# First block of a two-block transformer: turned rows, head turns and first loads put at other places

### What does this kernel compute?

```python
h = layer_norm(x, emb_ln_g, emb_ln_b)
for l in range(DEPTH):                       # DEPTH = 2
    mix = hybrid_mixer(h, w_in[l], ...)      # the change acts here and on the first norm
    h = layer_norm(ALPHA * h + mix, ...)
    h = layer_norm(ALPHA * h + memory_cross_attention(h, mem, ...), ...)
    h = layer_norm(ALPHA * h + (swiglu if l == 0 else moe_swiglu)(h, ...), ...)

# hybrid_mixer: z = h @ w_in; queries, keys, values and gate logits are slices of z
# 4 neighborhood heads (with a bias), 8 grouped heads, 4 latent heads: 16 in all
merged = (gates[:, :, 0] * (ya @ w_proj_a) + gates[:, :, 1] * (yb @ w_proj_b)
          + gates[:, :, 2] * (yc @ w_proj_c))
return merged @ w_out
```

### What was edited?

Five things are moved.

- Opening: the rows of the first norm are loaded by the weights' queue ahead of the weights, the second token tile by the same queue behind the first weight step; TensorE waits for the identity alone instead of five constants, and the other constants are loaded after the first norm's roots. VectorE cuts the second weight step ahead of the second tile's norm.
- The first two heads are turned inside the last gate step, halfway through its second tile, and their high parts are copied before that tile's sigmoid.
- The buffers of the cut heads lie in another tile (`dh`, `dl` for `xh`, `xl`), so that `xh`, `xl` are free for the turned rows.
- Rows of finished heads are turned in rounds 17 to 19, two column blocks each, and the last two blocks inside the first merge step, which waits for the columns it takes.
- The low cut of the first merge step is made in rounds 6 and 10 instead of with the last gate step.

```diff
-        QKH, QKL = (x[:, :, :].rearrange("p (b k j) n -> p b k (j n)", b=2, k=2) for x in (xh, xl))
+        QKH, QKL = (x[:, :, :].rearrange("p b (k n) -> p b k n", k=2) for x in (dh, dl))
...
         def sync_engine():
+            Y.dma_start(GR, A["emb_ln_g"].partition_broadcast(P)).then_inc(s_emb_rows, 16)
+            Y.dma_start(BR, A["emb_ln_b"].partition_broadcast(P)).then_inc(s_emb_rows, 16)
             for l in range(DEPTH):
-                load_linear(("in", l), A["w_in"][l], 0)
+                load_linear(("in", l), A["w_in"][l], 0, amid=(lambda: load_tokens(Y, 1)) if l == 0 else None)
...
         def pool_engine():
-            load_small(s_const, ident[:, :], C["ident"])
-            load_rows(A["emb_ln_g"], A["emb_ln_b"])
-            load_small(s_const, cmask[:, :, :], C["causal"])
...
+            load_small(s_ident, ident[:, :], C["ident"])
...
             root_norm("emb")
+            load_small(s_const, cmask[:, :, :], C["causal"])
...
+        def turn_head(a):
+            d, b = mixer_heads[a], 6 + a % 2
+            for j in range(2):
+                for t in range(NT):
+                    ins = T.transpose(bank[b][0:d["dk"], (2 * j + t) * P:(2 * j + t + 1) * P], (d["q"], d["k"])[j](t), ident[:, :])
+            ins.then_inc(s_qkt, 1)
+
+        def turn_first(l):
+
+            T.wait_ge(s_ready, l + 1)
+            turn_head(0)
+            turn_head(1)
+
+
+        SUMMED = (17, 18, 19)
+
+        def turn_summed(l, r):
+            T.wait_ge(s_av_out, HEAD["mix", l] + 4 * r + 4)
+            turn_round(("att", l), U, r)
...
+                if a is not None and a >= 2:
+
+                    T.wait_ge(s_qkl, n0 + a - 1)
+                    turn_head(a)
...
                     ins.then_inc(s_av, 1)
+                if i in SUMMED:
+                    turn_summed(name[1], SUMMED.index(i))
...
         def tensor_out(l):
 
+            def arrived(k):
+                if k == 2:
+                    turn_summed(l, 3)
+                if k % 2 == 0:
+                    T.wait_ge(s_xlo, 4 * TURN["att", l] + k // 2 + 1)
             s = STEP["merge", l]
-            piece(s, 0, BRANCHES1)
+            piece(s, 0, BRANCHES1, amid=arrived)
...
         def tensor_engine():
-            T.wait_ge(s_const, 80)
+            T.wait_ge(s_ident, 16)
             turn_residual("emb", 0)
...
-                multiply_all(("gate", l), beside=tensor_prepare_1(l))
-                T.wait_ge(s_ready, l + 1)
+                multiply_all(("gate", l), beside=tensor_prepare_1(l), amid=lambda: turn_first(l))
                 turn_heads(("mix", l))
-                T.wait_ge(s_av_out, HEAD["mix", l] + 16)
-                turn_rows(("att", l), U)
                 tensor_out(l)
...
                     cut_low(a)
+                if i in (6, 10):
+                    lo_cut(STEP["merge", name[1]], ((i - 6) // 4,))
+                if i - 1 in SUMMED:
+                    lo_columns(("att", name[1]), SUMMED.index(i - 1))
...
                     lo_cut(0, (1,))
...
+                    lo_cut(1)
+            lo_tile("emb", 1)
...
+                        if i == n - 1 and t == 1:
+                            hi_head(QKTURN["mix", name[1]], 0)
+                            hi_head(QKTURN["mix", name[1]], 1)
...
+                if i - 1 in SUMMED:
+                    hi_columns(("att", name[1]), SUMMED.index(i - 1))
```

More of the change, by code:

```diff
@@ L311, in program @@
         s_set = sem("constants_set")
+        s_ident, s_emb_rows = sem("ident_loaded"), sem("first_norm_rows_loaded")
         s_const, s_crow = sem("constants_loaded"), sem("column_rows_loaded")
@@ L434, in load_step, with load_linear @@
                     Y.dma_start(dst, src).then_inc(loaded(s, u)[0], 16)
-        def load_linear(name, w, c0):
+        def load_linear(name, w, c0, amid=None):
             v = w.rearrange("(k p) n -> p k n", p=P)
@@ L441, in load_linear @@
                 c0 += WIDTH[s]
+                if amid is not None and s == STEP[name]:
+                    amid()
         def load_branches(name, wa, wb, wc):
@@ L469, in load_experts, with load_tokens @@
                 Y.dma_start(dst, src).then_inc(q[f"ld{p % RAW_RING}"], 16)
+        def load_tokens(eng, t):
+            eng.dma_start(U[:, t, :], A["x"][0, t * P:(t + 1) * P, :]).then_inc(s_x[t], 16)
         def sync_engine():
+            Y.dma_start(GR, A["emb_ln_g"].partition_broadcast(P)).then_inc(s_emb_rows, 16)
+            Y.dma_start(BR, A["emb_ln_b"].partition_broadcast(P)).then_inc(s_emb_rows, 16)
             for l in range(DEPTH):
-                load_linear(("in", l), A["w_in"][l], 0)
+                load_linear(("in", l), A["w_in"][l], 0, amid=(lambda: load_tokens(Y, 1)) if l == 0 else None)
                 load_linear(("gate", l), A["w_in"][l], MAIN1)
@@ L535, in pool_engine @@
         def pool_engine():
-            load_small(s_const, ident[:, :], C["ident"])
-            load_rows(A["emb_ln_g"], A["emb_ln_b"])
-            load_small(s_const, cmask[:, :, :], C["causal"])
-            load_small(s_const, ropeb[:, :, :, :], C["rope_b"])
-            load_small(s_const, ropec[:, :, :, :], C["rope_c"])
-            load_small(s_const, iota[:, :], C["iota"])
+            load_small(s_ident, ident[:, :], C["ident"])
             load_small(s_crow, G[0:48, 0, 0:P], A["norm_g_2"].rearrange("l j (k p) -> (l j k) p", p=P))
@@ L547, in pool_engine @@
             root_norm("emb")
+            load_small(s_const, cmask[:, :, :], C["causal"])
+            load_small(s_const, ropeb[:, :, :, :], C["rope_b"])
+            load_small(s_const, ropec[:, :, :, :], C["rope_c"])
+            load_small(s_const, iota[:, :], C["iota"])
             for l in range(DEPTH):
@@ L640, in multiply, with multiply_all @@
                 piece(s, t, groups)
-        def multiply_all(name, groups=PLAIN, beside=(), first=0):
+        def multiply_all(name, groups=PLAIN, beside=(), first=0, amid=None):
             pieces = iter(beside)
-            for s in range(STEP[name] + first, STEP[name] + dict(PHASES)[name]):
-                multiply(s, groups)
+            end = STEP[name] + dict(PHASES)[name]
+            for s in range(STEP[name] + first, end):
+                if amid is None or s < end - 1:
+                    multiply(s, groups)
+                else:
+                    piece(s, 0, groups)
+                    piece(s, 1, groups, amid=halfway(amid))
                 next(pieces, None)
@@ L1101, in tensor_in @@
             piece(s + 1, 0)
+            if l == 0:
+                T.wait_ge(s_crow, 64)
+                T.transpose(bank[0][:, 0:56], G[0:56, 0, 0:P], ident[0:56, 0:56]).then_inc(s_cols_t, 1)
             turn_residual(norm, 1)
@@ L1210, in tensor_engine @@
         def tensor_engine():
-            T.wait_ge(s_const, 80)
+            T.wait_ge(s_ident, 16)
             turn_residual("emb", 0)
-            T.wait_ge(s_crow, 64)
-            T.transpose(bank[0][:, 0:56], G[0:56, 0, 0:P], ident[0:56, 0:56]).then_inc(s_cols_t, 1)
             for l in range(DEPTH):
                 tensor_in(l, "emb" if l == 0 else ("ln2", 0))
-                multiply_all(("gate", l), beside=tensor_prepare_1(l))
-                T.wait_ge(s_ready, l + 1)
+                multiply_all(("gate", l), beside=tensor_prepare_1(l), amid=lambda: turn_first(l))
                 turn_heads(("mix", l))
-                T.wait_ge(s_av_out, HEAD["mix", l] + 16)
-                turn_rows(("att", l), U)
                 tensor_out(l)
@@ L1398, in vector_norm @@
             if t == 0:
-                V.wait_ge(s_rows, 32 * (NORM[name] + 1))
+                if name == "emb":
+                    V.wait_ge(s_emb_rows, 32)
+                else:
+                    V.wait_ge(s_rows, 32 * NORM[name])
             for m in range(2):
@@ L1475, in vector_prepare_1 @@
             if l == 0:
+                V.wait_ge(s_const, 64)
                 vector_angles()
@@ L2035, in vector_engine @@
                     lo_cut(0, (1,))
[L2036 to L2040, removed]
-            for l in range(DEPTH):
-                vector_open("emb" if l == 0 else ("ln2", 0))
+                    lo_cut(1)
+            lo_tile("emb", 1)
+            V.wait_ge(s_cols_t, 1)
+            settle(V.tensor_copy(cols[:, :], bank[0][:, 0:56]))
+            for l in range(DEPTH):
+                own = cols[:, ROW_OWN + l:ROW_OWN + l + 1]
+                settle(V.tensor_scalar(own, own, 1.0 - lambda_init(l), None, ALU.mult))
+            for l in range(DEPTH):
+                if l > 0:
+                    vector_open(("ln2", 0))
                 vector_in(l)
-                vector_linear(("gate", l), beside=vector_prepare_1(l), first_cut=False)
-                V.wait_ge(s_ready, l + 1)
+                vector_linear(("gate", l), beside=vector_prepare_1(l), first_cut=False, next_cut=False)
                 vector_heads(("mix", l))
-                vector_turn(("att", l))
+                lo_columns(("att", l), 3)
```

(17 more changed lines are left out.)

### What does the profiler show before the change?

How to read it: one execution, slowest core, us unless ns; L and a number is a source line. 1 busy time by engine, 2 the same in 40 slices (tenths; PEclk the granted TensorE clock), 3 DMA queues, 4 the chain that set the end, 5 groups by cost and what they waited for, 6 DMA issues and landing times.

```text
span 3031.3 us, 36147 instructions
## 1 busy us (share of the span) xinstructions
PE 2906.1 (96%) x13789; PEld 2396.8 (79%) x13789; DVE 2056.0 (68%) x2735; ACT 1552.6 (51%) x1921; POOL 129.5 (4%) x139
## 2 busy tenths in 40 slices
PE   6999999899998999999999989999999999999999
PEld 5787778777777888888888868877778788777787
DVE  5758554557756989888998964577754544777644
ACT  2443434335433777777777744445543534355543
POOL 2100000020000000000000000010000000100000
PEclk9969999999999999999999989999999999999999
DMA  7405445363354999999999946453455566344453
GB/s 213 162 34 176 162 157 195 138 188 112 139 177 169 362 347 369 357 332 337 376 355 340 341 152 194 167 172 122 143 172 186 181 194 208 124 143 139 156 191 125
DMA packets 302403, 629.46 MB, mean 208 GB/s; under 512 B 19768, under 2 KB 136560, under 8 KB 302224
## 3 DMA queue, kind: packets, MB, share of 16 engines
q1 hardware_dynamic: 281952, 553.52, 52.2%
q10 hardware_dynamic: 15248, 58.72, 5.6%
q0 software_dynamic: 5024, 14.82, 2.2%
HBM read 625.94 MB, written 1.05 MB: 207 GB/s over the span
## 4 chain that ended last, share of the span: by engine, by line
PE 82%; DVE 10%; ACT 3%; DMA 2%; issue 1%; POOL 0%; SPq 0%; ACTq 0%; DVEq 0%; POOLq 0%
PE bank L611 21%; PE bank L613 21%; PE bank L612 21%; PE bank L782 9%; DVE w_lo L1273 5%; ACT w_hi L2140 2%; DMA raw_gu<-in_w_in 2%; PE bank L742 1%; PE bank L1027 1%; PE bank L935 1%; PE bank L944 1%; PE bank L793 1%; PE bank L1047 1%; PE bank L722 1%; PE bank L714 1%
## 5 line engine op out<-in xcount | busy, mean ns | idle before, releaser
L611 PE MATMUL bank<-w_hi,xT_hi 128*128 128x512 f32 (+2 forms) x2544 | 1004.8, 395 | 56.2 <-DVE w_lo L1273 19.6
L613 PE MATMUL bank<-w_hi,xT_lo 128*128 128x512 f32 (+2 forms) x2544 | 982.1, 386 | 0.0
L612 PE MATMUL bank<-w_lo,xT_hi 128*128 128x512 f32 (+2 forms) x2544 | 981.1, 386 | 0.0
L1273 DVE TENSOR_TENSOR w_lo<-raw_gu,w_hi 128x2048 fp32r<-128x2048 f32 (+2 forms) x238 | 531.8, 2261 | 191.7 <-ACT w_hi L2140 190.4
L611 PEld LDWEIGHTS bank<-w_hi,xT_hi 128*128 128x128 f32 x2544 | 481.9, 189 | 166.4 <-issue 31.4
L2140 ACT CAST w_hi<-raw_gu 128x2048 fp32r<-128x2048 f32 (+2 forms) x238 | 442.5, 1888 | 332.2 <-DMA raw_gu<-in_w_in 128.3
L613 PEld LDWEIGHTS bank<-w_hi,xT_lo 128*128 128x128 f32 x2544 | 480.8, 189 | 98.0
L612 PEld LDWEIGHTS bank<-w_lo,xT_hi 128*128 128x128 f32 x2544 | 482.6, 190 | 89.9 <-issue 1.0
L1759 DVE TENSOR_TENSOR down_lo<-raw_down,down_hi 128x2048 fp32r<-128x2048 f32 x55 | 126.1, 2293 | 311.7 <-ACT down_hi L2339 311.7
L2339 ACT CAST down_hi<-raw_down 128x2048 fp32r<-128x2048 f32 x55 | 104.9, 1907 | 242.3 <-PE bank L782 242.3
L1815 DVE TENSOR_TENSOR w_lo<-gates,w_hi 128x1024 fp32r<-128x1024 f32 (+1 forms) x150 | 168.6, 1167 | 0.9 <-DVE row_params L1864 0.6
(11 more groups left out here) (351 smaller groups left out, 4005.0 us busy)
## 6 DMA issues: line engine op xcount, KB each, us to landing
raw_gu<-in_w_in SPq DMA_DIRECT2D x152, 512.0 KB, 4.5
raw_down<-in_ffn_w_down ACTq DMA_DIRECT2D x55, 1024.0 KB, 4.9
raw_gu<-in_moe_w_gu SPq DMA_DIRECT2D x90, 512.0 KB, 7.5
gates<-in_moe_w_gu SPq DMA_DIRECT2D x82, 512.0 KB, 7.0
raw_gu<-in_ffn_w_gate SPq DMA_DIRECT2D x82, 512.0 KB, 4.5
raw_gu<-in_ffn_w_up SPq DMA_DIRECT2D x82, 512.0 KB, 5.7
gates<-in_moe_w_down SPq DMA_DIRECT2D x66, 512.0 KB, 6.0
raw_gu<-in_moe_w_down SPq DMA_DIRECT2D x48, 512.0 KB, 6.3
```

The costliest lines, as they stand in the source:

```text
L611: T.matmul(acc, ah[:, tok], bh, start=start, stop=False)
L612: T.matmul(acc, ah[:, tok], bl, start=False, stop=False)
L613: return T.matmul(acc, al[:, tok], bh, start=False, stop=stop)
L1273: V.tensor_tensor(wl[:, par, 4 * u:4 * u + 4, 0:width], raw_half(s, u)[:, :, 0:width], wh[:, par, 4 * u:4 * u + 4, 0:width].bitcast(F32), ...
```

### How long did it take before?

| what | value |
|---|---|
| timed executions, median | 3012.16 us (3005.68 to 3057.56, 3 runs) |
| profiled execution | 3032.62 us, span 3031.3 us |
| TensorE matmul busy | 2906.1 us, 96% |
| VectorE busy | 2056.0 us, 68% |
| ScalarE busy | 1552.6 us, 51% |
| chain that ended last | TensorE 82%, VectorE 10%, ScalarE 3%, DMA 2% |

### What was predicted before the run?

TensorE, busy 96% of the span, was taken as the bound; 4.4 + 2.6 + 7.6, about 14.5 us, plus a one-third chance of some 28 us from the clock, gave 2994 us, range 2966 to 3014.

### Did it help?

Faster: a run takes 0.52% less time than it did.

The change made the kernel a little faster: 2998.53 us (20 executions, 2994.46 to 3029.54) against 3014.59 us before (20 executions beside it, 3004.88 to 3057.56 and one of 4187.07), a ratio of 0.9948 with a 95% interval of 0.9925 to 0.997. That is 15.7 us, with 9 to 23 in the interval. The executions of each kernel whose mean granted clock is 0.987 or more, called here those at the higher clock, are 19 to 26 us faster in the median than the others.

The account below looks back on a forecast made before the run.

Parts of the forecast that it names:

- The term for the end of the attention: At the attention's end, turning rows in earlier rounds saves 2.6 us of hole plus a little over 1 us restart: 3.8 us, twice.
- The term for the opening: Kernel's opening: cutting the second weight step before the norm saves 3.4 us of hole and about 1 us of restart.
- The term for the heads: At the attention's opening, turning two heads inside the last gate step fills part of two holes: 1.3 us in each layer.
- the chance that a filled opening keeps the first attention at full clock: First layer's attention, at 0.50 from 155 on, would keep its clock up, winning some 28 us more; chance a third.
- What was feared: Low cuts in rounds 6 and 10 and late column copies stall TensorE, second attention falls to half clock: near 3030 us.

### Why was the prediction right, and where its terms were not?

**The main cause: the rows turned among the last heads.** The time moved from 3014.6 to 2998.5 us, ratio 0.9948 (0.9925 to 0.997), where 2994 us, 2966 to 3014, had been forecast. What carries the gain is that the rows of finished heads are turned in the attention's last rounds and amid the first merge step, in place of four alternations of turn, high cut and low cut after the last head. The stretch from the gate step to the output step in the first layer, at a clock of 1.00 but for short falls behind its waits, takes 102.9 us with the turns put back behind the last head and 98.3 us with the full change: 4.5 us. With the turned rows alone, against a kernel with neither part of the attention changed, it falls from 104.8 to 99.1 us. In the second layer the same two comparisons give 4.5 us (88.0 to 83.5) and 5.2 us (89.3 to 84.1). Those are 9 to 11 us of the 15.7, which has 9 to 23 in its interval. The kernel's time with the turned rows alone, 3001.7 against 3012.7 us, agrees, but its interval (0.9934 to 1.0016) would not settle it by itself; among the executions with a mean granted clock of 0.987 or more it is 12.3 us, 2998.8 against 3011.2.

**The term for the end of the attention was right in kind and a little small.** It counted 2.6 us of hole and a little over 1 us of restart, 3.8 us a layer. Measured were 4.5 us and more: 2.3 us less idle time, and 2.3 us less busy time at nearly the same count of matmuls, mostly the restart. The restart lasted longer than counted: ten merge matmuls at half clock cost 1.7 us with the rows put back behind the last head, fourteen cost 2.9 us in the kernel with only its opening changed. The Trainium skill, "TensorE: Matmul & The Clock Gate", "HAM oscillation — how this bites in real kernels", says that a wait can send the engine back to its lower rate, so that the work behind it starts slowly. The traces agree in kind: behind waits of 0.64, 1.03 and 1.40 us the granted clock fell to 0.50 and the merge's first matmuls then took mostly 0.63 us each, where without the waits they took mostly 0.39 or 0.40 us. In that section's example the waits are longer than these; here the measurement decides.

**The term for the opening was not found in the full change.** It put 4.4 us to the second weight step cut ahead of the second tile's norm, as kept to the end, and nothing to the earlier first transposes. The step that failed is that a lead of TensorE there lasts. The lead was even larger, 7.0 us by the start of the second tile's first step (39.54 to 32.59), of which 2.5 us came from the first transposes; but only 2.3 us were left at the 416-wide step and none at the gate step at 123 us. With the full change but the old opening the kernel took 3000.4 against 3014.3 us (ratio 0.9943), as much of a gain as with the new one. With the opening alone it took 3014.5 us against 3012.7 (ratio 1.0, 0.9972 to 1.0029). Among the executions with a mean granted clock of 0.987 or more, though, the opening alone took 3005.3 against 3011.2 us, and the opening with the early heads 3006.8 against 3012.7: some 6 us that no trace places and that are not found on top of the turned rows. Whether the opening is worth something by itself stays open.

In the full change the lead met the transfers. Sixteen pieces of the neighborhood bias, requested as soon as the opening is over, now came earlier too: from 33 to 44 us their queue took 28.9% of the transfer engines' time before and 97.6% after. ScalarE could start on the first half of the weights of the 416-wide step 8.4 us earlier (57.06 to 48.67), but on the second half only 2.3 us earlier (59.40 to 57.10). Behind the wait of 5.03 us the granted clock was 0.50 until 67.1 us, which by the half clock costs an estimated 2.9 us from 61.26 on and is enough for the rest of the lead; the kernel before had no such fall there. With the bias read from another table, in one execution, that second half was there at 52.8 us, TensorE's wait for the step shrank from 5.03 to 0.43 us, and the gate step came at 117.0 in place of 123.2 us. So the bias transfers hold up that step in the changed kernel; how much they held up the old one was not tried. The Trainium skill, "DMA: Bandwidth & Descriptors", "How a descriptor splits into AXI transactions", says that a descriptor which doesn't start on a 256-byte boundary also fetches the unused bytes in front of it. The measurement agrees in direction: nearly the same number of packets and bytes took 53.9% of the engines' time with bias rows that start 4 bytes apart, and 27.0% with the other table. That the start alone does it was not shown: those rows also overlap and are shorter.

**The term for the heads was too large.** 1.3 us a layer had been put to the two waits of 1.06 and 0.90 us at the attention's opening. One of them stays: the turning of a later head waits for a low cut on VectorE, which comes only after the bias sum and the maxima of the first head (151.84 to 153.43 us). The stretch from the gate step to the first turn of the rows shortened by 0.7 us (73.2 to 72.5). With this part alone the kernel took 3015.3 us against 3012.7 (ratio 1.0013, 0.9986 to 1.0041).

**The clock was not won.** A third had been given to the chance that a filled opening keeps the first attention at full clock, worth some 28 us. The size was right: the profiled pair won 31.2 us in the first attention's stretch where 5.0 us were won in the second's, whose attention ran at full clock in both, and the difference is the half clock. But with only the two heads turned early and the merge's low cuts moved, the second layer's attention ran at 0.50 from 700 to beyond 750 us behind a single wait of 0.90 us, and with the attention's old opening and its two waits, in two other kernels, both layers kept 1.00. In the traces at hand the clock fell with the old opening of the attention in one of six, with the new one in one of ten, and for a part of another. Of the executions with the clocks on record, 24 of 68 with the old opening of the attention and 13 of 54 with the new one lay below 0.987. That doesn't show that the change makes it rarer, nor that it does not; it stays open, and the 15.7 us of the medians may hold a few us of it.

**What was feared did not come.** The two low cuts of 2.27 us moved into rounds 6 and 10 left TensorE 99% busy at full clock, with VectorE busy 8.9 to 9.6 of 10 us. The second layer's attention did fall to half clock once, with the heads turned early alone, and that execution took 3030.0 us; but there the clock fell at 700 us and the first of the two cuts began at 715, so the cuts were not the cause.

So the total was near in part by luck. The terms were 4.4 us for the opening, of which nothing is found in the full change, and 1.2 us too much for the heads; against them stand 1.4 to 3.3 us more than counted at the end of the attention. What the traces place, 10 to 12 us, falls short of the 15.7; the rest lies within the interval and may be what the clock gave.

### What carries over to other kernels?

Between two stages look for work that can be cut in parts and done as its inputs get ready: four alternations across three engines behind the last head cost 4.5 to 5.7 us a layer, while the same transposes among the last rounds cost only their own time. A lead at the front of a chain that is fed by transfers is worth only what the next landing leaves of it, so follow it to the first later wait on a load before it is counted. A gain of clock is to be counted only where the same staging shows both levels for a reason that the change removes.

### What did the runs show of the hardware?

A fall of the clock can last through a stage in which the engine is never idle: in one attention of the kernel before, TensorE ran at 0.50 from 155.3 to 213.3 us, busy 10.00 of 10.00 us from 165 to 205, and in another kernel from 699.7 to 757.7 us, in both for 58.0 us. Both falls began within 0.2 us of the end of a wait of 0.90 us. The same programs kept 1.00 in their other layer, behind a wait as long.

Nearly the same number of packets and bytes on one queue (1007 and 2.11 MB, 1029 and 2.17 MB) took 53.9% or 27.0% of the transfer engines' time, depending on the rows of memory that they were read from, and with the costlier ones the weights on another queue came 4.3 us later.
